# An expert stage that visits its experts in another order: sorted by number of row blocks and alternated

**Profiler page.** One profiled execution on the slowest core, in us unless ns is written; L12 is line 12 of the kernel. 1 busy time (PEld: TensorE's weight loads), 2 busy tenths in 40 slices (PEclk: granted clock), 3 DMA queues, 4 the chain that ended last, 5 costly groups with the idle time before them and its releaser, 6 DMA issues. The chain is left out here.

```text
span 2141.8 us, 30225 instructions
## 1 busy us (share of the span) xinstructions
PE 1774.9 (83%) x7610; PEld 1216.8 (57%) x7611; DVE 1117.9 (52%) x1660; ACT 716.8 (33%) x804; POOL 311.0 (15%) x405
## 2 busy tenths in 40 slices
PE   6985994879999789999167999889999989988810
PEld 3444542744554555454156787778888877766610
DVE  5923777155566101111746666765545565667638
ACT  3331320221111111111225445645434454565512
POOL 2100000000000000000311131122222221211115
PEclk9998997989999899999569999999999999999955
DMA  7127202441111411110337677986656777798887
GB/s 236 35 92 148 95 13 118 138 167 60 47 42 60 147 59 50 59 59 20 137 138 271 240 262 262 320 290 231 239 176 214 256 254 245 260 317 301 279 324 322
DMA packets 152373, 373.97 MB, mean 175 GB/s; under 512 B 20864, under 2 KB 29136, under 8 KB 151280
## 3 DMA queue, kind: packets, MB, share of 16 engines
q1 hardware_dynamic: 136000, 314.38, 43.0%
q0 software_dynamic: 13872, 49.97, 6.3%
q10 hardware_dynamic: 2448, 8.91, 1.0%
HBM read 308.99 MB, written 64.23 MB: 174 GB/s over the span
## 5 line engine op out<-in xcount | busy, mean ns | idle before, releaser
L1418 DVE TENSOR_TENSOR split<-raw,split 128x2048 f32 (+1 forms) x188 | 430.2, 2289 | 155.2 <-ACT split L1325 137.2
L1053 PE MATMUL UP<-arena 128*128 128x512 f32 x1024 | 449.6, 597 | 9.5 <-issue 8.4
L1325 ACT ACTIVATE split<-raw 128x2048 f32 (+1 forms) x188 | 359.8, 1915 | 195.8 <-DMA raw<-in_moe_w 96.7
L1526 PE MATMUL H<-split,xH 128*128 x736 | 304.4, 414 | 65.4 <-DVE split L1418 63.6
L1053 PEld LDWEIGHTS UP<-arena 128*128 128x128 f32 x1024 | 193.8, 192 | 242.4 <-issue 241.0
L1528 PE MATMUL H<-split,xL 128*128 x736 | 295.7, 402 | 0.0
L1527 PE MATMUL H<-split,xH 128*128 x736 | 294.6, 400 | 0.0
L904 PE MATMUL UP<-arena 128*128 128x512 f32 x512 | 223.9, 596 | 0.0
L1526 PEld LDWEIGHTS H<-split,xH 128*128 128x128 f32 x736 | 142.4, 194 | 102.6 <-issue 75.7
L754 DVE SCALAR_TENSOR_TENSOR arena<-arena,UP 128x512 f32<-128x512 f32 x32 | 22.0, 687 | 329.8 <-ACT arena L524 328.2
L904 PEld LDWEIGHTS UP<-arena 128*128 128x128 f32 x512 | 96.8, 191 | 116.4 <-issue 115.9
(11 more groups left out here) (234 smaller groups left out, 1902.5 us busy)
## 6 DMA issues: line engine op xcount, KB each, us to landing
raw<-in_moe_w SPq DMA_DIRECT2D x384, 512.0 KB, 4.7
arena<-in_x SPq DMA_DIRECT2D x32, 512.0 KB, 4.3
arena<-y_d SPq DMA_DIRECT2D x32, 512.0 KB, 18.4
arena<-W_d SPq DMA_DIRECT2D x16, 512.0 KB, 3.3
arena<-in_ssm_w_out SPq DMA_DIRECT2D x2, 4096.0 KB, 13.4
arena<-T_d SPq DMA_DIRECT2D x16, 512.0 KB, 3.6
arena<-G_d SPq DMA_DIRECT2D x32, 256.0 KB, 4.1
h_d<-arena SPq DMA_DIRECT2D x16, 512.0 KB, 2.9
```

The source lines that it names most:

```text
L1053: last = nc.tensor.matmul(UP[nh][:, BK * vg:BK * vg + BK], hT[i % 2][:, P * k:P * k + P], w[:, D * vg + BK * nh:D * vg + BK * nh + BK], st ...
L1325: nc.scalar.activation(out, raw[j % RAW][:, :], ACT.Copy).then_inc(s_pH, 1)
L1418: sub = lambda out, a, h: nc.vector.tensor_tensor(out=out, in0=a, in1=h.bitcast(F32), op=ALU.subtract)
L1526: nc.tensor.matmul(out, aH, wH[:, at], start=start, stop=False)
```

**Timings so far.**

- measured: 2131.74 us (2130.0 to 2137.38)
- profiled execution: 2143.81 us, span 2141.8 us
- PE busy: 1774.9 us (83%)
- DVE busy: 1117.9 us (52%)
- ACT busy: 716.8 us (33%)
- DMA: 373.97 MB, mean 175 GB/s
- split by VectorE (L1418, 188 of 128x2048): 430.2 us, 2289 ns each
- split by ScalarE (L1325, 188): 359.8 us, 1915 ns each
- loads of weight pieces: 384 of 512 KB

**Reference program.**

```python
def hier_moe(h, w_group, w_expert, w1, w3, w2):
    ...
    expert_id = (g_idx * EXPERTS_PER_GROUP + e_local).reshape(-1).astype(jnp.int32)
    ...
    counts = jnp.bincount(expert_id, length=N_EXPERTS)
    starts = jnp.cumsum(counts) - counts
    padded = ((counts + ROW_BLOCK - 1) // ROW_BLOCK) * ROW_BLOCK
    pad_end = jnp.cumsum(padded)
    pad_start = pad_end - padded
    dest = pad_start[sorted_e] + (jnp.arange(nk) - starts[sorted_e])
    ...
    def expert_block(args):
        xb, e = args
        return (jax.nn.silu(xb @ w1[e]) * (xb @ w3[e])) @ w2[e]

    yr = lax.map(expert_block, (xr, blk_e)).reshape(cap, d)
    out = jnp.zeros((n, d), f32).at[row_token].add(yr.astype(f32) * row_gate[:, None])
```

**Modification.** Each expert gets a key, 32 times its number of blocks plus 31 minus its number (expert 0 gets 4096 more), its rank by that key, and the position whose bit-reversed number is that rank. Two small products on TensorE spread the blocks and numbers of the experts in their new order, and the block start of each expert, over all partitions. The nine operations that make the block words move ahead of the operations that use the block starts. The loader reads the expert of each position from `blk`. In the expert stage, the last piece (5) of a new expert is split at the start of the step where the old expert had several blocks (`ended`), and at its old place otherwise.

```diff
+        rt_kn, rt_kd, rt_on, rt_po = rv(2, NE), rv(2, NE), rv(2, NE), rv(2, NE)
+        rt_kb, rt_gt, rt_pos, rt_dg, rt_R = rv(NE), rv(NE), rv(NE), rv(NE), rv(NE)
+        rt_kc = rv(2)
+        rt_rk = rv(1)
+        rt_nb, rt_key, rt_nbo, rt_ord = rt_kn[:, 0, :], rt_kn[:, 1, :], rt_on[:, 0, :], rt_on[:, 1, :]
...
+                    for b in range(4):
+                        nc.gpsimd.iota(spread[:, EG * b:EG * b + EG], pattern=[[4, 2], [8, 2], [16, 2]],
+                                       base=b // 2 + 2 * (b % 2), channel_multiplier=0).then_inc(s_tri, 1)
...
+            link(nc.vector.tensor_copy(rt_R, spread))
+            link(ts(rt_kb, iof[:, 0:NE], -1.0, float(NE - 1), ALU.mult, ALU.add))
+            link(ts(rt_kb[:, 0:1], rt_kb[:, 0:1], 4096.0, None, ALU.add))
...
             link(ts(rt_nb, rt_ci, 1.0, None, ALU.max))
+            link(stt(out=rt_key, in0=rt_nb, scalar=float(NE), in1=rt_kb, op0=ALU.mult, op1=ALU.add))
+            link(tt(out=rt_kd, in0=rt_kn, in1=ident[:, 0:NE].unsqueeze(1).broadcast_to([P, 2, NE]), op=ALU.mult))
+            link(red(rt_kc, rt_kd, AX.X, ALU.add))
+            link(ts(rt_gt, rt_key, rt_kc[:, 1:2], None, ALU.is_gt))
+            link(red(rt_rk, rt_gt, AX.X, ALU.add))
+            link(ts(rt_pos, rt_R, rt_rk, None, ALU.is_equal))
+            link(ts(rt_po[:, 0, :], rt_pos, rt_kc[:, 0:1], None, ALU.mult))
+            link(ts(rt_po[:, 1, :], rt_pos, pf, None, ALU.mult))
+            dve.sem_inc(s_or, 1)
             link(nc.vector.memset(rt_one, 1.0))
-            link(nc.vector.tensor_tensor_scan(rt_be, rt_one, rt_nb, 0.0, ALU.mult, ALU.add))
-            link(tt(out=rt_bs, in0=rt_be, in1=rt_nb, op=ALU.subtract))
-
+            dve.wait_ge(s_on, 1)
+
+            link(nc.vector.tensor_copy(rt_on.rearrange("p v e -> p (v e)"), AX2[1][:, P:P + 2 * NE]))
+            link(nc.vector.tensor_tensor_scan(rt_be, rt_one, rt_nbo, 0.0, ALU.mult, ALU.add))
+            link(tt(out=rt_bs, in0=rt_be, in1=rt_nbo, op=ALU.subtract))
+            link(tt(out=rt_gt, in0=rt_pos, in1=rt_bs, op=ALU.mult))
+            link(red(rt_rk, rt_gt, AX.X, ALU.add))
+            link(ts(rt_dg, ident[:, 0:NE], rt_rk, None, ALU.mult))
+            dve.sem_inc(s_or, 1)
+
+            be = rt_be
+            link(ts(rt_bk, be, pf, None, ALU.is_le))
...
+            link(red(rt_eb[:, 3:4], rt_bk[:, 0:NE - 1], AX.X, ALU.add))
+            link(nc.vector.tensor_copy(blk[:, WORDS * NBT + 1:WORDS * NBT + 1 + NE], rt_ord[0:1, :]))
+            dve.wait_ge(s_on, 2)
+
+            link(nc.vector.tensor_copy(rt_bs, AX2[1][:, 2 * P:2 * P + NE]))
             link(stt(out=rt_S, in0=rt_bs.unsqueeze(1).broadcast_to([P, NT, NE]), scalar=128.0,
                      in1=AX2[0][:, :].rearrange("p (i e) -> p i e", i=NT), op0=ALU.mult, op1=ALU.add))
...
-            be = rt_be
-            link(ts(rt_bk, be, pf, None, ALU.is_le))
...
-            link(red(rt_eb[:, 3:4], rt_bk[:, 0:NE - 1], AX.X, ALU.add))
             dve.sem_inc(s_rt, 1)
...
             nc.tensor.matmul(AX2[1][:, 0:NE], ones, rt_tot, start=True, stop=True).then_inc(s_rk, 1)
+            pe.wait_ge(s_or, 1)
+            nc.tensor.matmul(AX2[1][:, P:P + 2 * NE], ones[0:NE, :], rt_po[0:NE].rearrange("p v e -> p (v e)"),
+                             start=True, stop=True).then_inc(s_on, 1)
+            pe.wait_ge(s_or, 2)
+            nc.tensor.matmul(AX2[1][:, 2 * P:2 * P + NE], ones[0:NE, :], rt_dg[0:NE, :], start=True, stop=True).then_inc(s_on, 1)
...
             with sp.Fori(0, NE - 1) as i:
+                e = word(sp, i + (WORDS * NBT + 2), NE - 1)
                 for j in range(NPC):
                     sp.wait_ge(s_pL, NPC * i + (NPC + j + 1 - RAW))
-                    region.load_piece(sp, weights, i + 1, j)
+                    region.load_piece(sp, weights, e, j)
...
                     new = word(act, NBT + g - 1, 1)
-                    single = new - word(act, 3 * NBT + g - 1, 1)
+                    ended = word(act, 3 * NBT + g - 1, 1)
+                    single = new - ended
                     freed = word(act, 2 * NBT + g - 1, 1)
                     with act.If(single > 0):
                         high(e, 2)
+                        act.nop()
+                    with act.If(ended > 0):
+                        high(e, 5)
                         act.nop()
...
                 if not peeled:
-                    with act.If(new > 0):
+                    with act.If(single > 0):
                         high(e, 5)
                         act.nop()
```

More of the change, by code:

```diff
@@ L145, in build_mixer @@
         rt_M1, rt_M2, rt_M, rt_P, rt_S = rv(NT, NE), rv(NT, NE), rv(NT, NE), rv(NT, NE), rv(NT, NE)
-        rt_tot, rt_nb, rt_one, rt_be, rt_bs = rv(NE), rv(NE), rv(NE), rv(NE), rv(NE)
+        rt_tot, rt_one, rt_be, rt_bs = rv(NE), rv(NE), rv(NE), rv(NE)
         rt_ci = rv(NE).bitcast(I32)
@@ L167, in build_mixer @@
         free = R4[:, 1000:1000 + NBT]
+        spread = R4[:, 1100:1100 + NE].bitcast(I32)
         ohP = R5[:, 0:2 * NT * P].rearrange("p (i j m) -> p i j m", i=NT, j=2)
@@ L240, in build_mixer @@
         s_rk = sem("ranks_ready")
+        s_or = sem("expert_keys_sorted")
+        s_on = sem("expert_order_ready")
         s_tri = sem("routing_constants")
@@ L782, in _ @@
             dve.wait_ge(s_lc, NT)
-            dve.wait_ge(s_tri, 6)
+            dve.wait_ge(s_tri, 10)
             dve.wait_ge(s_zt, NT)
@@ new lines, in _ @@
+            link(nc.vector.tensor_tensor_scan(rt_be, rt_one, rt_nbo, 0.0, ALU.mult, ALU.add))
[6 more added lines that the diff above has]
+            link(ts(rt_bk, be, pf, None, ALU.is_le))
+            link(red(rt_eb[:, 0:1], rt_bk, AX.X, ALU.add))
@@ new lines, in _ @@
+            link(ts(rt_eb[:, 0:1], rt_eb[:, 0:1], float(NE - 1), None, ALU.min))
+            link(ts(rt_bk, be, rt_b1, None, ALU.is_equal))
+            link(red(rt_eb[:, 1:2], rt_bk[:, 0:NE - 1], AX.X, ALU.add))
+            link(red(rt_eb[:, 2:3], rt_bk[:, 0:NE - 2], AX.X, ALU.add))
+            link(ts(rt_mu, rt_nbo, 1.5, None, ALU.is_ge))
+            link(tt(out=rt_bk, in0=rt_bk, in1=rt_mu, op=ALU.mult))
+            link(red(rt_eb[:, 3:4], rt_bk[:, 0:NE - 1], AX.X, ALU.add))
+            link(nc.vector.tensor_copy(blk[:, WORDS * NBT + 1:WORDS * NBT + 1 + NE], rt_ord[0:1, :]))
@@ L1103, in _ @@
             pe.wait_ge(s_rt, 4)
-            pe.wait_ge(s_tri, 6)
+            pe.wait_ge(s_tri, 10)
             pe.wait_ge(s_lc, NT)
@@ L1458, in step @@
                     new = word(dve, NBT + g - 1, 1)
-                    single = new - word(dve, 3 * NBT + g - 1, 1)
+                    ended = word(dve, 3 * NBT + g - 1, 1)
+                    single = new - ended
                     freed = word(dve, 2 * NBT + g - 1, 1)
@@ L1462, in step @@
                         low(e, 2)
+                        dve.nop()
+                    with dve.If(ended > 0):
+                        low(e, 5)
                         dve.nop()
@@ L1480, in step @@
                 if not peeled:
-                    with dve.If(new > 0):
+                    with dve.If(single > 0):
                         low(e, 5)
@@ L1713, in build @@
         gates = sb("gates", [P, NT, 2], F32)
-        blk = sb("blk", [1, WORDS * NBT + 1], I32)
+        blk = sb("blk", [1, WORDS * NBT + 1 + NE], I32)
         one = lambda k: a[k][0]
```

**Outcome.** Slower: a run takes 1.2% more time than it did.

The changed kernel takes 2159.33 us (median of 4 runs, 2150.39 to 2163.36), against 2130.94 us before (4 runs): ratio 1.0121, 95% interval 1.0083 to 1.0158. It is slower by 28 us, 1.2%. The profiled execution took 2159.8 us, with a span of 2158.0 us.

What follows compares the result with a forecast made beforehand. It took TensorE as the bound of plain expert-stage steps, with six-split steps waiting for late pieces. 34 us saved by the order, less 7 us for routing, gave net -27 us: 2105 us, range 2085 to 2128.

Steps and rivals of the forecast that it cites:

- the order: Expert stage: 13 six-split steps become first blocks of many-block experts; extra 62 us in place of 96.5, 34 us saved.
- the routing: Routing, overlapped by nothing: new VectorE operations, moved block-table operations and an exposed TensorE trip add 7 us.
- splitting piece 5 early: Expert stage, steps after a many-block expert: makes little difference by itself, since TensorE is the bound there.
- A plain step: Expert stage: a step splitting at most three weight pieces takes 18.13 us, with TensorE the bound.
- a step with six: Expert stage: a step starting an expert after a one-block expert splits six weight pieces and costs 5.7 us extra.
- the best such pair: Expert stage: first and last block after a one-block expert took 38.28 us, 2.0 over two plain steps; 2.6 taken.
- The five other steps that open an expert: Expert stage: the six-split steps outside the 13 changed ones, counted at 5.7 us of extra each.
- the pieces 0 and 1 are not needed at once: Expert stage: in 13 six-split steps the next expert's first pieces can wait, so the extra is 2.6 us each.
- The rival: Expert stage: six-split steps stay long, early piece 5 costs 13 steps 1 us, routing 7: 2145 us; chance 0.08.

**Why the prediction was wrong.**

**What was forecast.** 2105 us, 27 us faster: 34 us saved by the order, 7 us paid for the routing, and nothing either way for splitting piece 5 early. Measured: 2159.33 against 2130.94 us, ratio 1.0121 (1.0083 to 1.0158).

**The main cause.** It is the early split of a new expert's last weight piece (piece 5 of its six), not the order and not the routing. That split alone, put into the kernel before, makes 2156.54 us of 2131.74. Taken out of the changed kernel, it leaves 2120.61 us, 0.39% faster than before (ratio 0.9961, interval 0.9939 to 0.9982). The step of the prediction that failed reads: splitting piece 5 earlier makes little difference, since TensorE is the bound in those steps. TensorE was indeed busy without a gap in those steps before the change, but only because the row split that it takes from VectorE in the middle of a step came 2.6 us before it was needed. The early piece held that row split up by 3.7 us, and each of the 13 steps concerned took 1.7 us more.

**How it costs.** A step is one row block; its length is the distance from one `hm` to the next. The early piece acts in the 13 steps that follow an expert with two or three blocks (a many-block expert). In such a step TensorE transposes the first half of the next block's rows into `XB`; ScalarE writes its high part (`xH`), VectorE its low part (`xL`), which together is the row split; and only then can TensorE transpose the second half into `XB`. The hidden split (`hH`, `hL`) does the same for the hidden rows of the old block, which the products of `YB` take. In the kernel before, the step that begins with `hm` at 1250.60 us:

```profile
1255.55 0.69 DVE L1418 TENSOR_TENSOR xL<-XB,xH 128x512 fp32r<-128x512 f32 x1 [4.27 <-ACT xH L1331]
...
1258.66 0.39 PE L1528 MATMUL H<-split,xL 128*128 x1
1258.90 0.60 PE L1522 MATMUL XB<-ident,xg 128*128 128x128 f32 x4
1259.25 0.48 PE L1526 MATMUL YB<-split,hH 128*128 x1
```

`xL` ends at 1256.24 us and TensorE needs it at 1258.90. In the changed kernel ScalarE, idle for 4.2 us after the silu, splits piece 5 first (1.9 us); VectorE needs ScalarE's part for its own (2.3 us), so the two stand one behind the other, and `xL` comes 8.6 us after `hm` in place of 5.0. TensorE waits (`hm` at 1492.44 us, `xL` from 1501.08 to 1501.76):

```profile
1500.54 0.39 PE L1577 MATMUL H<-split,xL 128*128 x1
1501.82 0.66 PE L1571 MATMUL XB<-ident,xg 128*128 128x128 f32 x4 [0.89 <-DVE xL L1463]
1502.71 0.49 PE L1575 MATMUL YB<-split,hH 128*128 x1 [0.23 <-issue]
```

All 13 steps look like this. Counted from `hm`, the first `xL` starts at 5.0 us before and at 8.7 after (means), the second transposes at 8.30 and 9.48, and the first product of `YB` at 8.65 and 10.35. That is 1.70 us, and the steps grew by 1.69 (19.49 to 21.18 us; 1.78 in the old order with the early split alone). Two thirds are the wait for the row split. The remaining 0.5 us lies between the transposes and the first product of `YB`; the profile puts it down to issue, and whether the hidden split, which there ends 0.3 us before that product, has a part in it was not separated.

The waits of TensorE over the expert stage, changed kernel (engine, line, waited for: us in total, times, longest us):

```profile
PE H L1575 <- DVE split L1463: 48.0, 22, 2.9
PE YB L1575 <- DVE hL L1463: 19.6, 14, 2.5
PE XB L1571 <- DVE xL L1463: 13.6, 15, 1.5
```

and the kernel before:

```profile
PE H L1526 <- DVE split L1418: 63.6, 31, 3.2
PE YB L1526 <- DVE hL L1418: 12.7, 15, 2.5
...
PE XB L1522 <- DVE xL L1418: 0.6, 1, 0.6
```

The wait for the row split is what the early piece brings: 0.6 to 13.6 us here, and 14.6 us in the old order with the early split alone. The wait for the hidden split grew in the changed kernel (12.7 to 19.6 us) but not in the old order with the early split (10.4), and so is not the cause. The waits for weight pieces went down by 16 us. The Trainium skill states under "Engine vs sequencer instructions" in "PSUM — Partial Sum Buffer" that the queues of ScalarE, VectorE and GpSimdE are strict FIFO. The trace agrees: on VectorE `xL` starts at 1501.08 us, straight after the piece split that began at 1498.87.

**Place or transfers.** With the same split moved a few operations later, behind the hidden split, the kernel took 2119.65 us and those steps 19.52 us, although the buffer is still freed earlier than before. With half of the weight bytes left out, the steps stayed at 21.09 us. With every split at half its width, the early piece stayed where it was but held `xL` up by only 1.6 us, less than the 2.6 to spare: the second transposes started at 8.3 us as before, and from silu to silu the step took 17.80 us, as in the kernel with piece 5 late (17.81; 19.46 in the changed kernel). So it is the place in the queues, and not an earlier load that collides with something.

**What stays open there.** The early split costs 39 us in the new order and 25 in the old. The 13 steps give 21 to 23 us in both; TensorE's granted clock in them was 1.00 before and after, so the clock has no part in it. In the new order the other steps are longer too, by 0.6 us for first blocks of many-block experts and 0.5 for their last ones (TensorE idle for 1.6 us in each of the latter, against 0.9 with piece 5 late); they return to 22.5 and 16.9 us with piece 5 behind the hidden split. Why was not separated.

**The order: right in kind, the size off.** A plain step, with at most three piece splits, was taken at 18.13 us, and a step with six, which opens an expert after a one-block expert, at 5.7 us more. For the first and last block of a many-block expert that follows a one-block expert the forecast took only 2.6 us over two plain steps, because the best such pair before took 2.0 over. The mark had moved between the two readings. Where pieces 0 and 1 are split at the end of a step, VectorE comes to `hm` only after piece 1. In the kernel before, one row of ScalarE and two of VectorE:

```profile
1267.74 0.60 ACT L1341 ACTIVATE sil<-H 128x512 f32<-128x512 f32 x1 [0.18 <-PE H L1528]
...
1267.88 2.29 DVE L1418 TENSOR_TENSOR split<-raw,split 128x2048 f32 x1 [0.17 <-issue]
1270.09 0.68 DVE L1438 TENSOR_TENSOR hm<-sil,H 128x512 f32<-128x512 f32 x1
```

`hm` starts 2.35 us after its silu here, and 0.63 us after it where no piece stands ahead. This makes most of the difference between the 19.5 and 16.7 us of the alternating steps: from silu to silu they take 17.8 and 18.4 us. The two plain steps of 36.26 us run from an on-time `hm` to another; the pair of 38.28 us runs from a late one to an on-time one, so it was 3.7 us over, not 2.0. With piece 5 late, the new order's group of three (first block, last block, one-block expert: 22.66 + 16.82 + 19.53 = 59.01 us, from a late `hm` to a late one) stands 4.6 us over three plain steps, where 2.6 were counted: 13 x 2.0 = 26 us too small. The five other steps that open an expert and the middle block of the three-block expert came out shorter than counted by 14 us together. The stage falls by 20.5 us where 34 were forecast (911.1 to 890.6 us, two kernels that differ in order alone); in the timed runs the order is worth 11 us (2131.67 to 2120.61).

**Why a six-split step stays long.** That the pieces 0 and 1 are not needed at once does not make it short: 22.66 us with piece 5 late, against 22.9 us for the three steps before that followed a light step. Halving the work of the splits brought it from 23.27 to 22.24 us (from silu to silu, 23.10 to 21.49), halving the loads to 21.43. Neither is the bound by itself. By estimate from the rows, VectorE's six splits take 6 x 2.29 = 13.7 us, its five other operations 3.4, and the idle start of a step 3 to 4, so its queue alone comes to some 21 us; with cheaper splits ScalarE waits for DMA instead (2.71 and 2.65 us). No run halves both, so how the two share the step stays open.

**The routing: right in size, without effect.** It was forecast at 7 us and grew by 6.8 (66.1 to 72.9 us). Yet the routing alone, with the old order, measured 2131.67 us against 2131.74. In its profile the mixer ahead of the routing ended 8.5 us sooner than before (1018.78 against 1027.32 us), which would make up for it; that this is the reason in the timed runs is not shown.

**The rival.** The prediction named the way to slower: the order saves nothing, the early piece 5 holds up row and hidden splits by 1 us in 13 steps, and the routing's 7 us come on top, with 2145 us. Its own terms add up to 2131.7 + 13 + 7 = 2152. Of these the early piece came true, at 1.7 us a step and in the right 13 steps, through the row split; the order did save something, and the routing added nothing. The weight given to slower, 8 in 100, was too small. The rows to price it were at hand: the row split stood 2.6 us ahead of its use in each of the 13 steps, and the early piece would put 1.9 and 2.3 us, one behind the other, ahead of it.

**What to carry to other kernels.**

Before moving work to an earlier place in an engine's queue, look at what stands behind it, and at how long after that the bottleneck engine takes the result. Here the row split had 2.6 us to spare; work that held it up by 3.7 us cost 1.7 us each time, work that held it up by 1.6 cost nothing, and the full work a few places later cost nothing. That an engine is busy without a gap does not say how near its inputs are to being late. A change made of parts is best timed in parts: a reordering worth 11 us was hidden under a queue placement that lost 39. When step lengths are read from one instruction, check that it stands at the same point of each step: here a piece split ahead of it moved it by 1.7 us, and 2.0 us of extra were read where 3.7 were paid.

**What the runs showed of the hardware that was not expected.**

The mixer stage, whose instructions the change leaves alone except for four small iotas, ended at 1027.3 and 1025.0 us in the profiles of the two kernels with the old routing, and at 1017.6 to 1020.1 us in those of the six with the new one (start of the routing's first cast on VectorE). The difference builds up in pieces: the last weight load of the mixer's first product started at 344.2 and 342.3 us in the former, and at 340.7, 338.5 and 336.6 in three of the latter. No run isolates the cause.

ScalarE's idle time at the start of each step that follows a many-block expert, put down to issue, is 3.6 to 4.9 us over all traces. In the program this stretch holds register reads of the block words and a chain of conditional branches, and ScalarE begins the step's work only after it. The Trainium skill gives about 108 ns for a compare-and-branch ("Advanced Engine Details and Errata", "Control Flow Timing"). No run here times one branch by itself.
